# SGU gate jobs moved ahead of the norm, attention output norm moved into the next head, pooling groups in reverse

## The chip, the cores and the metric

One Trainium2 chip, all 8 cores, the same program on each; core b computes batch element b (2048 positions x 1024 channels), and the cores exchange nothing. The metric is the device time of one execution, of the slowest core, in microseconds (us). The engines are TensorE (PE), VectorE (DVE), ScalarE (ACT), GpSimd (POOL) and SyncE (SP); each works through its own queue in the order in which the program emits the instructions, and they wait for one another on semaphores.

## The reference, cut to what matters

Two layers. Each normalises x, projects it to nine pieces, runs three branches on them, gates and merges them, and adds the result to x.

```
for l in range(2):
    h = rms_norm(x, pre_g);  z = h @ w_in
    q, k, v, g_a, p_in, g_b, s_u, s_v, g_c = split(z)
    # attention branch, 4 heads, two softmaxes per head, chunks of 64
    o   = (softmax(q1 k1) - lam * softmax(q2 k2)) v
    y_a = rms_norm(o, subln_g) * (1 - lam_init)        # over the head's 128 channels
    # pooling branch: 4 groups of 128 channels, windows of 2, 4, 8, 16 frames
    y_b = ((trailing_mean(p_in) - p_in) @ pool_w + pool_b) * pool_scale
    # SGU branch: blocks of 128 positions, 4 channel groups
    v_  = layer_norm(gelu(s_v), ln_g, ln_b)            # over all 512 channels
    y_c = gelu(s_u) * (w_s @ v_ + b_s)                 # w_s mixes the 128 positions
    ys  = [y_a, y_b, y_c] * silu([g_a, g_b, g_c])
    out = (sum_n sigmoid(h @ w_merge_n + b_n) * (ys_n @ w_branch_n)) @ w_out
    x   = x + rms_norm(out, post_g)
```

## The kernel before

The whole x of a core (X, 16 tiles of 128 positions) and the normalised, transposed h (HT, bf16, channels on partitions) stay in SBUF. Weights come in blocks through RING, a ring of three slots; a block is loaded when the slot three blocks back is given up by `release_block` (its DMA is issued on GpSimd's queue, L111, and waits there for TensorE's last read of the slot). The order of blocks in a layer is V, GA, QK0 to QK3, PIN, GB, SV, GC, SU, then those of the merge.

A small scheduler (`Sched.op`, called for every instruction) keeps, for each named region, its last writer and its readers since, and lets an engine wait for exactly those. It does not reorder: each engine's queue holds its instructions in the order of emission. A `barrier` between stages makes every engine but TensorE wait for all that the others have been given so far.

A projection (`proj_fm`, L292, and `proj_tm`, L304) is eight matmuls of 128x128 by 128x512 into one PSUM bank, followed by an eviction; the bank comes from a counter `rr["b"]`, which goes up by one for each. A layer runs these stages:

- A: norm, transposes, V projection.
- GA and QK of head 0: the gate g_a goes through Silu into YA.
- Attention, heads 0 to 3, of 72 items each. An item is one pair (256 queries, 128 keys): scores (L462), on diagonal items a mask (L467), exp on ScalarE into PTB (L485), the product with VA (L498). Scores are emitted two items ahead. After the last item of each block of queries VectorE normalises and subtracts into OUN and takes the sum of squares (L505 to L519). Between items stand background jobs: the QK projection of the next head into bank 7 (after items 7, 15, ..., for heads 0 to 2), and the transposes of the head before (`te_job`, two halves of eight tiles, also bank 7, after items 5 and 11). At the end of a head: Sqrt of all 16 sums on ScalarE (L530), reciprocal (L533) and 16 scalings into ONB on VectorE (L536). For head 3 both halves of `te_job` follow at once. A `te_job` (L548, L553) transposes ONB and multiplies it into YA.
- Pooling, groups 0 to 3 (windows 2, 4, 8, 16): PIN projection, copied by ScalarE into PIN; on VectorE one, two, three or four doubling additions over 2048 positions (L596) and a subtraction (L604, L610); meanwhile the GB projection and Silu; then the group's map (L624), ScalarE's scale and bias into TMPB (L628), and GpSimd's product into YB (L631).
- SV projection (L304), Gelu into GV, mean and variance on VectorE (L652 to L656), then Sqrt and reciprocal of all 16 tiles (L660 to L664).
- SGU loop over 16 tiles t: `norm(t+1)` (ScalarE scale and shift into VN, L689; VectorE times ln_g, L692, plus ln_b into VNB, L694), `mix(t)` (four matmuls, L706), VectorE's bias add straight from PSUM into YC (L710), then up to two gate jobs. A gate job is a projection of one channel group by 512 positions, Silu or Gelu into TMPB (two buffers, by the counter's parity, L678), and GpSimd's product into YC (L680). The jobs of 512 positions (four Silu, four Gelu) are queued once their four tiles are in YC, so tiles 0 to 2 have none; what is left runs after the loop.
- C: merge gates (L749), branch products (L766), output projection (L803), post norm and residual.

Of the kernel before, what the change touches and what calls it, by code (L numbers as in the profile page):

```python
# [9 lines left out]
AF = mybir.ActivationFunctionType  # L10
# [125 lines left out]
def build(n_layers=L, stop=None):  # L136
# [44 lines left out]
    def bank(b):  # L181
        return PS[:, b, :]
# [82 lines left out]
    try:  # L265
      for l in range(n_layers):
# [43 lines left out]
          with nc.sbuf_tensor(f"LAMV_{l}", [128, 4, 64], F32) as LAMV, \  # L310
# [132 lines left out]
              for h in range(4):  # L443
# [32 lines left out]
                  for i in range(n_items):  # L476
# [48 lines left out]
                      if te_now and i in (5, 11):  # L525
                          te_now.pop(0)()
                  while bg:
                      bg.pop(0)()
                  chk(f"H{h}_" + str(l))
                  S.op("act", lambda: act.activation(out=ST2[:, 16:32], in_=ST2[:, 0:16], func=AF.Sqrt,  # L530
                                                     scale=1.0 / 128, bias=EPS),
                       reads=[f"oss{t}" for t in range(NT)], writes=["osq"])
                  S.op("dve", lambda: dve.reciprocal(out=ST2[:, 32:48], in_=ST2[:, 16:32]), reads=["osq"],  # L533
                       writes=["orstd"])
                  for t in range(NT):
                      S.op("dve", lambda t=t: dve.tensor_scalar(out=ONB[:, t, :], in0=OUN[:, t, :],  # L536
                                                                scalar1=ST2[:, 32 + t:33 + t], scalar2=None,
                                                                op0=ALU.mult),
                           reads=[f"oun{t}", "orstd"], writes=[f"onb{t}"])
# [18 lines left out]
                  pend_te[:] = [te_job(h, 0), te_job(h, 1)]  # L558
# [8 lines left out]
          with nc.sbuf_tensor(f"YB_{l}", [128, 4, T], BF16) as YB, nc.sbuf_tensor(f"YC_{l}", [128, 4, T], BF16) as YC:  # L567
              with nc.sbuf_tensor(f"PIN_{l}", [128, 16 + T], F32) as PIN, \
# [12 lines left out]
                  for g in range(4):  # L581
# [5 lines left out]
                      if g == 3:  # L587
                          release_block()
# [30 lines left out]
                      if g == 3:  # L619
                          release_block()  # L620
# [15 lines left out]
              with nc.sbuf_tensor(f"LNG_{l}", [128, 3, 512], F32) as LNG, \  # L636
# [22 lines left out]
                  release_block()  # L659
                  S.op("act", lambda: act.activation(out=ST2[:, 32:48], in_=MV[:, :, 1], func=AF.Sqrt, scale=1.0,  # L660
# [7 lines left out]
                  W, wregc = next_block("GC")  # L668
                  Wgc = W[:, 0:4096].rearrange("p (k n) -> p k n", k=8)
                  W, wregu = next_block("SU")  # L670
                  Wsu = W[:, 0:4096].rearrange("p (k n) -> p k n", k=8)
                  jobs = []

                  def gate_job(Wx, wregx, func, c, tb, rel):
                      def job():
                          def ev(b):
                              tbf = rr["b"] % 2
                              S.op("act", lambda: act.activation(out=TMPB[:, tbf, :], in_=bank(b), func=func),  # L678
                                   reads=[bankreg(b)], writes=[f"tmpb{tbf}"])
                              S.op("pool", lambda: pool.tensor_tensor(  # L680
                                  out=YC[:, c, tb * 512:(tb + 1) * 512], in0=YC[:, c, tb * 512:(tb + 1) * 512],
                                  in1=TMPB[:, tbf, :], op=ALU.mult), reads=[f"tmpb{tbf}"], writes=[f"yc{c}_{tb}"])
                          proj_fm(Wx, wregx, c * 128, tb, ev, banks=(4, 5, 6, 7))
                          if rel:
                              release_block()
                      return job
# [11 lines left out]
                  for t in range(NT):  # L698
                      vb = t % 2
                      if t + 1 < NT:  # L700
                          norm(t + 1)
                      b = t % 4

                      def mix(vb=vb, b=b):
                          for g in range(4):
                              ins = pe.matmul(out=PS[:, b, g * 128:(g + 1) * 128], lhsT=VNB[:, vb, g * 128:(g + 1) * 128],  # L706
                                              rhs=SW[:, g, :], start=True, stop=True, skip_group_check=True)
                          return ins
                      S.op("pe", mix, reads=[f"vnb{vb}", "sw"], writes=[bankreg(b)])
                      S.op("dve", lambda b=b, t=t: dve.tensor_tensor(  # L710
                          out=YC[:, :, t * 128:(t + 1) * 128], in0=PS[:, b, :].rearrange("p (g i) -> p g i", g=4),
                          in1=LNG[:, 2, :].rearrange("p (g i) -> p g i", g=4), op=ALU.add),
                          reads=[bankreg(b), "lng2"], writes=[f"yc{c}_{t // 4}" for c in range(4)])
                      if t % 4 == 3:
                          tb = t // 4
                          for c in range(4):
                              jobs.append(gate_job(Wgc, wregc, AF.Silu, c, tb, rel=(tb == 3 and c == 3)))
                          for c in range(4):
                              jobs.append(gate_job(Wsu, wregu, AF.Gelu, c, tb, rel=(tb == 3 and c == 3)))
                      for _ in range(2):  # L720
                          if jobs:
                              jobs.pop(0)()
# [179 lines left out]
```

How the kernel before makes its waits and increments, by code:

```python
    def _wait(self, eng, deps):  # L66
        for k, v in deps.items():
            if k == "pe" and eng == "pe":
                continue
            if self.seen[eng].get(k, 0) >= v:
                continue
            s = self.sem[k] if k in self.sem else self.dsem[k]
            self.E[eng].wait_ge(s, v)
            self.seen[eng][k] = v
# [15 lines left out]
    def op(self, eng, fn, reads=(), writes=()):  # L90
# [5 lines left out]
        ins = fn()  # L96
        self.cnt[eng] += 1
        ins.then_inc(self.sem[eng], 1)
        t = (eng, self.cnt[eng])
# [36 lines left out]
def build(n_layers=L, stop=None):  # L136
# [117 lines left out]
    def chk(tag, **tens):  # L254
        if stop == tag:
            S.barrier(hard=True)
            for name, ap in tens.items():
                d = nc.dram_tensor("dbg_" + name, list(ap.shape), F32, kind="ExternalOutput").ap()
                S.dma("pool", "dbg", d, ap)
            nc.gpsimd.wait_ge(S.dsem["dbg"], S.dcnt["dbg"])
            while open_stacks:
                open_stacks.pop().close()
            raise _Stop()
# [565 lines left out]
                          if last:  # L829
                              S.dma("sp", "out", y_d[t * 128:(t + 1) * 128, :], X[:, t, :], reads=[f"x{t}"])
                      release_block()
                      release_block()
              S.barrier()
              chk("C" + str(l))
    except _Stop:
        S.barrier(hard=True)
        for t in range(NT):
            S.dma("sp", "out", y_d[t * 128:(t + 1) * 128, :], X[:, t, :], reads=[f"x{t}"])
    nc.sync.wait_ge(S.dsem["out"], S.dcnt["out"])
    return nc
```

## Time and profile before

| | us |
|---|---|
| median of the two runs shown (1789.24 to 1793.10) | 1791.17 |
| the profiled execution | 1785.27 |
| its span, first to last instruction, slowest core (core 7) | 1784.2 |
| TensorE busy | 1530.2 (86%) |
| ScalarE busy | 779.5 (44%) |
| VectorE busy | 718.4 (40%) |
| GpSimd busy | 408.5 (23%) |

The spans of the eight cores lie between 1765.8 and 1784.2. A busy share counts every stage alike; which wait matters is read from the chain of waits and the timeline. In rows, `PS` is PSUM, `L498` a line of the kernel, `<-` points from what is written to what is read, and in waits from who waits to whom it waits for.

### The profile page before, as it was taken

Reading aid. Unit: us, or ns where it says so; the run is one execution under the profiler, and the core shown is the slowest. Engines: PE = TensorE matmul, PEld = TensorE weight load, DVE = VectorE, ACT = ScalarE, POOL = GpSimd, SP = SyncE. Lnnn points to the kernel's source line nnn. Section 1 sums busy time; section 2 is a strip of 40 time slices with the busy share of each in tenths; the row PEclk is TensorE's granted clock in tenths of the full one; section 3 lists DMA queues with packets and bytes.
Section 4 is the critical chain, followed back from the end, with each engine's and each line's share of the span. In section 5 each row is a group of like instructions: output and inputs, shape, how many; then the busy total and the mean of one; then the engine's idle time right before and its main releaser. Section 6 shows DMA issues by size and latency. Waiting matters only on the chain.

```text
span 1784.2 us, 28239 instructions; the slowest of 8 cores (1765.8 to 1784.2 us)
## 1 busy us (share of the span) xinstructions
PE 1530.2 (86%) x9248; PEld 803.5 (45%) x9248; DVE 718.4 (40%) x1518; ACT 779.5 (44%) x1352; POOL 408.5 (23%) x361
## 2 busy tenths in 40 slices
PE   0499898897779999999937998998788699999998
PEld 0245565563334444444413455666533344444443
DVE  0523554444456222422354144554444542234224
ACT  0624666673336322422354255666544453233223
POOL 1000000001206533633430000000022263345335
PEclk9999999998989999999967998998898899999999
DMA  9111101100320443253430101101003114446343
GB/s 247 23 24 25 25 2 25 25 2 1 47 46 0 81 75 64 47 107 76 72 56 13 24 13 25 25 2 25 1 1 65 27 22 86 80 74 172 67 71 113
DMA packets 43358, 88.15 MB, mean 49 GB/s; under 512 B 2256, under 2 KB 33744, under 8 KB 39120
## 3 DMA queue, kind: packets, MB, share of 16 engines
q0 software_dynamic: 36592, 65.57, 22.1%
q1 hardware_dynamic: 6624, 20.78, 3.4%
q8 instruction: 78, 1.28, 0.3%
q14 instruction: 64, 0.52, 0.1%
HBM read 143.53 MB, written 8.39 MB: 85 GB/s over the span
## 4 chain that ended last, share of the span: by engine, by line
PE 76%; DVE 11%; ACT 5%; issue 4%; DMA 2%; SPq 1%; POOL 1%; DVEq 0%; ACTq 0%; POOLq 0%
PE PS L749 17%; PE PS L292 16%; PE PS L498 9%; PE PS L766 9%; PE PS L462 7%; PE PS L304 7%; PE PS L803 6%; PE PS L467 2%; ACT JA L340 2%; DMA LAMV<-lam_rep 1%; DVE VNB L694 1%; DVE WA L596 1%; DVE XS L351 1%; DMA RING<-w_c 1%; PE PS L359 1%
## 5 line engine op out<-in xcount | busy, mean ns | idle before, releaser
L292 PE MATMUL PS<-HT,RING 128*128 128x512 bf16 x1792 | 411.9, 387 | 2.7 <-DVE YA L553 2.7
L485 ACT ACTIVATE PTB<-PS 128x512 bf16<-128x512 f32 x576 | 300.7, 573 | 140.7 <-PE PS L462 95.0
L749 PE MATMUL PS<-HT,RING 128*128 128x512 bf16 x1536 | 342.0, 379 | 2.0 <-DMA RING<-w_c 2.0
L753 ACT ACTIVATE GT<-PS,VPP 128x512 bf16<-128x512 f32 x192 | 131.5, 687 | 348.0 <-PE PS L749 348.0
L498 PE MATMUL PS<-VA,PTB 128*128 128x130 bf16 x2176 | 227.6, 228 | 51.4 <-DVE ONB L536 37.0
L292 PEld LDWEIGHTS PS<-HT,RING 128*128 128x128 bf16 x1792 | 174.9, 99 | 205.6 <-issue 18.8
L462 PE MATMUL PS<-QK 128*128 128x256 bf16 (+1 forms) x1152 | 241.1, 278 | 0.0
L749 PEld LDWEIGHTS PS<-HT,RING 128*128 128x128 bf16 x1536 | 150.2, 98 | 183.7 <-issue 2.9
L498 PEld LDWEIGHTS PS<-VA,PTB 128*128 128x128 bf16 x2176 | 155.3, 101 | 102.1 <-issue 76.4
L111 POOL DMA_DIRECT2D RING<-w_in_p x22 | 19.5, 888 | 654.8 <-PE PS L498 361.2
L772 DVE TENSOR_TENSOR M<-PS,GT 128x512 f32<-128x512 f32 x64 | 44.3, 692 | 285.3 <-ACT GT L753 238.4
L778 POOL TENSOR_TENSOR M<-M 128x512 f32<-128x512 f32 x64 | 80.6, 1259 | 255.9 <-DVE M L775 255.9
L359 PE MATMUL PS<-IDENT,XS 128*128 128x128 bf16 x256 | 28.8, 282 | 116.2 <-DVE XS L351 116.2
L304 PE MATMUL PS<-RING,HT 128*128 128x512 bf16 x512 | 124.3, 408 | 0.0
L803 PE MATMUL PS<-RING,MG 128*128 128x512 bf16 x512 | 111.2, 379 | 0.0
L462 PEld LDWEIGHTS PS<-QK 128*128 128x128 bf16 x1152 | 100.5, 101 | 16.6
L680 POOL TENSOR_TENSOR YC<-YC,TMPB 128x512 bf16<-128x512 bf16 x64 | 82.8, 1318 | 74.7 <-ACT TMPB L678 74.7
L784 POOL TENSOR_TENSOR MG<-M 128x512 bf16<-128x512 f32 x64 | 81.0, 1266 | 60.4 <-DVE M L781 60.4
L631 POOL TENSOR_TENSOR YB<-YB,TMPB 128x512 bf16<-128x512 bf16 x32 | 35.9, 1149 | 238.1 <-ACT TMPB L628 238.1
L826 POOL TENSOR_TENSOR X<-X,OT 128x512 f32<-128x512 f32 x64 | 81.0, 1266 | 36.6 <-DVE OT L822 31.7
L304 PEld LDWEIGHTS PS<-RING,HT 128*128 128x128 bf16 x512 | 53.4, 105 | 69.0 <-issue 17.5
L781 DVE TENSOR_TENSOR M<-PS,GT 128x512 f32<-128x512 f32 x64 | 44.3, 692 | 97.1 <-POOL M L778 95.3
(107 smaller groups left out, 1523.0 us busy)
## 6 DMA issues: line engine op xcount, KB each, us to landing
RING<-w_c POOLq DMA_DIRECT2D x32, 1152.0 KB, 9.6
RING<-w_in_p POOLq DMA_DIRECT2D x14, 1024.0 KB, 9.5
X<-x SPq DMA_DIRECT2D x16, 512.0 KB, 14.1
RING<-w_out_p POOLq DMA_DIRECT2D x8, 1024.0 KB, 9.2
y<-X SPq DMA_DIRECT2D x16, 512.0 KB, 2.7
RING<-w_in_p POOLq DMA_DIRECT2D x8, 512.0 KB, 6.3
GREP<-pre_g_rep SPq DMA_DIRECT2D x2, 512.0 KB, 12.6
GREP<-post_g_rep SPq DMA_DIRECT2D x2, 512.0 KB, 5.3
```

Source lines behind the costliest of these rows:

```text
L292: ins = pe.matmul(out=bank(b), lhsT=W[:, k, col0:col0 + 128], rhs=HTb(k, tb), start=(k == 0), stop=(k == 7))
L304: ins = pe.matmul(out=PS[:, b, 0:n], lhsT=HT[:, k, t * 128:(t + 1) * 128], rhs=W[:, k, 0:n], start=(k == 0), stop=(k == 7))
L462: ins = pe.matmul(out=Sb[:, m, c0:256], lhsT=QK[:, hb, 2, kt * 128:(kt + 1) * 128], rhs=QK[:, hb, m, qb * 256 + c0:(qb + 1) * 256], start= ...
L485: S.op("act", lambda: act.activation(out=PTB[:, pb_, :, c0:256], in_=Sb[:, :, c0:256], func=AF.Exp, scale=0.125), reads=[bankreg(sb)], wri ...
L498: ins = pe.matmul(out=Ob[:, a, 0:130], lhsT=PTB[:, pb_, m, j * 128:(j + 1) * 128], rhs=VA[:, kt, h, 0:130], start=(kt == 0 and j == 0), st ...
L680: S.op("pool", lambda: pool.tensor_tensor(out=YC[:, c, tb * 512:(tb + 1) * 512], in0=YC[:, c, tb * 512:(tb + 1) * 512], in1=TMPB[:, tbf, : ...
L749: ins = pe.matmul(out=bank(b), lhsT=W[:, (n * 8 + k) * 128:(n * 8 + k + 1) * 128], rhs=HTb(k, tb), start=(k == 0), stop=(k == 7))
L753: S.op("act", lambda n=n, b=b, gi=gi: act.activation(out=GT[:, gi, n, :], in_=bank(b), func=AF.Sigmoid, bias=pp(l, n * 8 + c)), reads=[ban ...
L766: ins = pe.matmul(out=bank(b), lhsT=W[:, o:o + 128], rhs=Yn[:, k, tb * 512:(tb + 1) * 512], start=(k == 0), stop=(k == 3))
L784: S.op("pool", lambda gi=gi, c=c, tbl=tbl: pool.tensor_tensor(out=MG[:, c, tbl * 512:(tbl + 1) * 512], in0=M0[:, gi, :], in1=M1[:, gi, :], ...
L803: ins = pe.matmul(out=bank(b), lhsT=MG[:, k, tl * 128:(tl + 1) * 128], rhs=Wo[hc][:, k, :], start=(k == 0), stop=(k == 7))
L826: S.op("pool", lambda hc=hc, t=t, ob_=ob_: pool.tensor_tensor(out=X[:, t, hc * 512:(hc + 1) * 512], in0=X[:, t, hc * 512:(hc + 1) * 512], ...
```

## The change

Three parts.

1. The norm at the end of a head (Sqrt, reciprocal, 16 scalings) becomes a job, `norm_job`, which heads 0 to 2 leave to the next head; there it runs after item 3, and the two halves of `te_job` after items 8 and 13 instead of 5 and 11. For head 3 all three run at once at the end, as before.
2. The pooling groups run in the order 3, 2, 1, 0. The two slots are released at the last group as before.
3. In the SGU stage the Silu gate writes YC directly (`gc_job`, no product). The 16 `gc_job`s stand first in the list of jobs and the 16 `su_job`s (Gelu into TMPB, product on GpSimd) after them; eight `gc_job`s are emitted right after the SV projection, ahead of the Sqrt, and the rest two per tile from tile 0. VectorE's bias add now writes TMPB, in the buffer t mod 2, and GpSimd multiplies it into YC.

```
-                      if te_now and i in (5, 11):
+                      if te_now and i in (3, 8, 13):
                           te_now.pop(0)()
...
-                  S.op("act", lambda: act.activation(out=ST2[:, 16:32], in_=ST2[:, 0:16], func=AF.Sqrt, ...
-                  S.op("dve", lambda: dve.reciprocal(out=ST2[:, 32:48], in_=ST2[:, 16:32]), ...
-                  for t in range(NT):
-                      S.op("dve", lambda t=t: dve.tensor_scalar(out=ONB[:, t, :], in0=OUN[:, t, :], ...
+                  def norm_job(h):
+                      def job():
+                          (the same three operations)
+                      return job
...
-                  pend_te[:] = [te_job(h, 0), te_job(h, 1)]
+                  pend_te[:] = [norm_job(h), te_job(h, 0), te_job(h, 1)]
                   if h == 3:
                       for j in pend_te:
                           j()
...
-                  for g in range(4):
+                  for g in (3, 2, 1, 0):
...
-                      if g == 3:
+                      if g == 0:
                           release_block()
...
+                  def gc_job(c, tb, rel):
+                      def job():
+                          def ev(b):
+                              S.op("act", lambda: act.activation(out=YC[:, c, tb * 512:(tb + 1) * 512], in_=bank(b),
+                                                                 func=AF.Silu),
+                                   reads=[bankreg(b)], writes=[f"yc{c}_{tb}"])
+                          proj_fm(Wgc, wregc, c * 128, tb, ev, banks=(4, 5, 6, 7))
+                          if rel:
+                              release_block()
+                      return job
+                  def su_job(c, tb, rel):
+                      def job():
+                          def ev(b):
+                              tbf = rr["b"] % 2
+                              S.op("act", lambda: act.activation(out=TMPB[:, tbf, :], in_=bank(b), func=AF.Gelu),
+                                   reads=[bankreg(b)], writes=[f"tmpb{tbf}"])
+                              S.op("pool", lambda: pool.tensor_tensor(
+                                  out=YC[:, c, tb * 512:(tb + 1) * 512], in0=YC[:, c, tb * 512:(tb + 1) * 512],
+                                  in1=TMPB[:, tbf, :], op=ALU.mult), reads=[f"tmpb{tbf}"], writes=[f"yc{c}_{tb}"])
+                          proj_fm(Wsu, wregu, c * 128, tb, ev, banks=(4, 5, 6, 7))
+                          if rel:
+                              release_block()
+                      return job
+                  jobs = [gc_job(c, tb, rel=(tb == 3 and c == 3)) for tb in range(4) for c in range(4)]
+                  jobs += [su_job(c, tb, rel=(tb == 3 and c == 3)) for tb in range(4) for c in range(4)]
+                  for _ in range(8):
+                      jobs.pop(0)()
                   S.op("act", ... func=AF.Sqrt ...), writes=["ssq"])
...
                       S.op("pe", mix, reads=[f"vnb{vb}", "sw"], writes=[bankreg(b)])
-                      S.op("dve", lambda b=b, t=t: dve.tensor_tensor(
-                          out=YC[:, :, t * 128:(t + 1) * 128], in0=PS[:, b, :].rearrange("p (g i) -> p g i", g=4),
-                          in1=LNG[:, 2, :].rearrange("p (g i) -> p g i", g=4), op=ALU.add),
-                          reads=[bankreg(b), "lng2"], writes=[f"yc{c}_{t // 4}" for c in range(4)])
-                      if t % 4 == 3:
-                          (four Silu and four Gelu gate_jobs of tb = t // 4 are appended to jobs)
+                      S.op("dve", lambda b=b, vb=vb: dve.tensor_tensor(out=TMPB[:, vb, :], in0=bank(b), in1=LNG[:, 2, :],
+                                                                       op=ALU.add),
+                           reads=[bankreg(b), "lng2"], writes=[f"tmpb{vb}"])
+                      S.op("pool", lambda vb=vb, t=t: pool.tensor_tensor(
+                          out=YC[:, :, t * 128:(t + 1) * 128], in0=YC[:, :, t * 128:(t + 1) * 128],
+                          in1=TMPB[:, vb, :].rearrange("p (g i) -> p g i", g=4), op=ALU.mult),
+                          reads=[f"tmpb{vb}"], writes=[f"yc{c}_{t // 4}" for c in range(4)])
                       for _ in range(2):
                           if jobs:
                               jobs.pop(0)()
```

## Rows read from the trace of the kernel before

**Rows 1.** The page: its span, and the chain that ended last, shares by engine.

```profile
span 1784.2 us, 28239 instructions; the slowest of 8 cores (1765.8 to 1784.2 us)
...
PE 76%; DVE 11%; ACT 5%; issue 4%; DMA 2%; SPq 1%; POOL 1%; DVEq 0%; ACTq 0%; POOLq 0%
```

**Rows 2.** Waits: engine and line, what it waited for; us in total, times, longest.

```profile
PE PS L498 <- DVE ONB L536: 37.0, 6, 6.2
...
PE PS L624 <- DVE WA L610: 16.4, 4, 6.5
...
PE PS L624 <- DVE WB L610: 8.6, 2, 4.4
...
PE PS L292 <- DVE YA L553: 2.7, 4, 0.8
```

**Rows 3.** Timeline, step to the second head (161.59: first head); start us, us.

```profile
161.59 5.06 ACT L485 ACTIVATE PTB<-PS 128x512 bf16<-128x512 f32 x10
...
216.62 0.82 PE L462 MATMUL PS<-QK 128*128 128x256 bf16 x6
...
219.94 1.28 ACT L530 ACT_TABLE_LOAD   x1 [3.58 <-DVE JO L519]
...
222.76 1.58 ACT L485 ACTIVATE PTB<-PS 128x512 bf16<-128x512 f32 x3
...
225.64 0.60 ACT L485 ACTIVATE PTB<-PS 128x512 bf16<-128x512 f32 x1 [0.26 <-PE PS L462]
...
234.03 0.69 DVE L429 CAST QK<-PS 64x512 bf16<-64x512 f32 x1
```

**Rows 4.** Windows: stretch, its length, busy us (instructions) by engine; PEclk, DMA share, GB/s.

```profile
223.60:229.40 5.80, 5.79 (x44) 5.12 (x45) 1.54 (x8) 3.72 (x7) 0.00 (x0) 0.50 0.00 0
...
464.20:470.00 5.80, 5.80 (x20) 2.37 (x21) 0.00 (x0) 3.47 (x5) 4.02 (x4) 0.71 0.01 1
...
538.40:583.00 44.60, 41.57 (x225) 19.43 (x224) 29.51 (x33) 27.38 (x40) 30.23 (x23) 1.00 0.00 0
```

**Rows 5.** Chain in order of time: start us, us, engine, tile, line, instructions.

```profile
489.07 29.35 PE PS L304 x128
...
597.00 5.18 PE PS L749 x24
```

**Rows 6.** Timeline, end of the SV projection to the first gate jobs.

```profile
520.25 1.28 ACT L660 ACT_TABLE_LOAD   x1 [1.16 <-DVE MV L656]
...
525.21 0.58 PE L706 MATMUL PS<-SW,VNB 128*128 128x128 bf16 x4 [6.81 <-DVE VNB L694]
...
533.09 5.44 PE L292 MATMUL PS<-HT,RING 128*128 128x512 bf16 x16
```

**Rows 7.** Timeline, one tile of the SGU loop; ACT and DVE only.

```profile
559.02 0.60 ACT L678 ACTIVATE TMPB<-PS 128x512 bf16<-128x512 f32 x1 [1.13 <-PE PS L292]
...
559.51 0.81 ACT L689 ACTIVATE VN<-GV,ST 128x512 f32<-128x512 bf16 x1
...
560.42 1.29 DVE L692 TENSOR_TENSOR VN<-VN,LNG 128x512 f32<-128x512 f32 x1 [0.79 <-ACT VN L689]
...
561.81 0.69 DVE L694 TENSOR_TENSOR VNB<-VN,LNG 128x512 bf16<-128x512 f32 x1
...
562.42 0.68 DVE L710 TENSOR_TENSOR YC<-PS,LNG 128x512 bf16<-128x512 f32 x1
```

**Rows 8.** Timeline, hand-overs between GpSimd and the others; end of SGU, start of C.

```profile
587.48 3.37 POOL L680 TENSOR_TENSOR YC<-YC,TMPB 128x512 bf16<-128x512 bf16 x3 [2.70 <-ACT TMPB L678]
...
588.72 0.60 ACT L678 ACTIVATE TMPB<-PS 128x512 bf16<-128x512 f32 x1 [0.96 <-POOL YC L680]
...
604.09 0.69 DVE L775 TENSOR_TENSOR M<-PS,GT 128x512 f32<-128x512 f32 x1 [0.17 <-PE PS L766]
...
604.94 1.25 POOL L778 TENSOR_TENSOR M<-M 128x512 f32<-128x512 f32 x1 [5.24 <-DVE M L775]
```

**Rows 9.** Groups by line and shape: busy us, mean ns; idle before, releaser.

```profile
L678 ACT ACT_TABLE_LOAD x16 | 20.5, 1283 | 25.1 <-PE PS L292 25.1
```

More of the change, by code:

```diff
@@ L529, in build @@
                   chk(f"H{h}_" + str(l))
[L530 to L534, printed above, removed]
-                  for t in range(NT):
[L536 to L539, printed above, removed]
+                  def norm_job(h):
+                      def job():
+                          S.op("act", lambda: act.activation(out=ST2[:, 16:32], in_=ST2[:, 0:16], func=AF.Sqrt,
+                                                             scale=1.0 / 128, bias=EPS),
+                               reads=[f"oss{t}" for t in range(NT)], writes=["osq"])
+                          S.op("dve", lambda: dve.reciprocal(out=ST2[:, 32:48], in_=ST2[:, 16:32]), reads=["osq"],
+                               writes=["orstd"])
+                          for t in range(NT):
+                              S.op("dve", lambda t=t: dve.tensor_scalar(out=ONB[:, t, :], in0=OUN[:, t, :],
+                                                                        scalar1=ST2[:, 32 + t:33 + t], scalar2=None,
+                                                                        op0=ALU.mult),
+                                   reads=[f"oun{t}", "orstd"], writes=[f"onb{t}"])
+                      return job
                   def te_job(h, half):
@@ L618, in build @@
                           proj_fm(Wg, wregg, g * 128, tb, ev, banks=ALLB)
-                      if g == 3:
+                      if g == 0:
                           release_block()
@@ L659, in build @@
                   release_block()
+                  W, wregc = next_block("GC")
+                  Wgc = W[:, 0:4096].rearrange("p (k n) -> p k n", k=8)
+                  W, wregu = next_block("SU")
+                  Wsu = W[:, 0:4096].rearrange("p (k n) -> p k n", k=8)
+                  def gc_job(c, tb, rel):
[25 more added lines that the diff above has]
+                      jobs.pop(0)()
                   S.op("act", lambda: act.activation(out=ST2[:, 32:48], in_=MV[:, :, 1], func=AF.Sqrt, scale=1.0,
@@ L667, in build @@
                   chk("SV" + str(l), GV=GV[:], MV=MV[:], ST2=ST2[:])
[L668 to L686, printed above, removed]
                   def norm(t):
@@ L709, in build @@
                       S.op("pe", mix, reads=[f"vnb{vb}", "sw"], writes=[bankreg(b)])
-                      S.op("dve", lambda b=b, t=t: dve.tensor_tensor(
-                          out=YC[:, :, t * 128:(t + 1) * 128], in0=PS[:, b, :].rearrange("p (g i) -> p g i", g=4),
-                          in1=LNG[:, 2, :].rearrange("p (g i) -> p g i", g=4), op=ALU.add),
-                          reads=[bankreg(b), "lng2"], writes=[f"yc{c}_{t // 4}" for c in range(4)])
-                      if t % 4 == 3:
[L715 to L719, printed above, removed]
+                      S.op("dve", lambda b=b, vb=vb: dve.tensor_tensor(out=TMPB[:, vb, :], in0=bank(b), in1=LNG[:, 2, :],
[5 more added lines that the diff above has]
+                          reads=[f"tmpb{vb}"], writes=[f"yc{c}_{t // 4}" for c in range(4)])
                       for _ in range(2):
```

## Prediction

> **What bounds the kernel now.** I read the page first, then the chain of waits, then the list of who waited for whom, and then the timeline of the few stretches in which TensorE stands still. TensorE carries 76% of the chain [rows 1], so an edit pays only where TensorE waits today, and costs only where it makes TensorE wait. The list of waits names the places near the change: 37.0 us in six waits at the step from one attention head to the next, 16.4 and 8.6 us in the pooling stage [rows 2], and the start of the SGU stage, where TensorE does nothing from the end of the SV projection at 518.42 (489.07 + 29.35) [rows 5] to the first mix at 525.21 and reaches full work only at 533.09 [rows 6]. From 518.42 to the first matmul of the C stage at 597.00 the SGU part takes 78.6 us [rows 5]. Layer 1 repeats all of this, so each term below is worked for layer 0 and doubled.
>
> **Head change (six times, heads 0 to 2 of both layers).** Before, ScalarE's queue holds Sqrt, which waits for the last sum of squares until 219.94, then loads Exp again, and the first exp of the next head starts at 222.76 [rows 3]. After, the Sqrt stands behind exps 0 to 3. The score tiles for them are issued from 216.62; ten exps take 5.06 us where nothing holds them [rows 3], so four take 2.0, and with half a microsecond for the first score tile they end near 219.2, before 219.94. The Sqrt therefore starts when it did, and exp number 4, not 0, starts at 222.76. Before, exp number 4 started at 225.64 [rows 3]: gain 2.88 each, 17.3 us. TensorE still stands from about 219.6 to 223.5, because the two table loads are now inside the loop; that is near the wait of 4.2 us (8.6 in two [rows 2]) that ended at 464.2, after which the granted clock was 0.71 for 5.8 us [rows 4], so I let the clock fall as it does today (0.50 from 223.6 to 229.4 [rows 4]). If it does not fall, items of 0.72 (2.88 / 4) become items of 0.51 for these 5.8 us, some 1.7 us more each.
>
> The transposes move from items 5 and 11 to 8 and 13. Both they and the background QK projections (items 7, 15, ...) use bank 7. Today the projection at item 7 waits for the YA update, 2.7 us in four waits [rows 2]. After, the transposes at item 8 wait for the two casts of that projection (0.69 each [rows 3], 1.6 with the hand-over) less one item of 0.5: 1.1 each. Four times 0.4 more: 1.7 us lost. The sixteen scalings of ONB move beside exps 4 to 9; VectorE has no other work there before item 7, which is their cover; without it they would push the casts by their own length. **Attention: 15.6 us saved;** lower bound 10 (three items instead of four), upper bound 26 (no clock fall).
>
> **Pooling order.** Each group's chain on VectorE starts at its own PIN copies and ends in its own L624; ahead of it stands only its own GB projection. The waits (16.4 and 8.6 us in six [rows 2]) belong to the groups with 4, 8 and 16 frames, and come in another order but at the same size. The slow clock after the longest one moves from the SV projection to the next group's projections. The two slots are still released after the last group's projections. Nothing ends sooner or later: **0**, within one wait of 6.5 us either way per layer if the shifted slow clock lands badly or well.
>
> **SGU stage, head of it.** After, eight gate jobs stand behind SV: 64 matmuls at 0.216 (24 take 5.18 [rows 5]), 13.8 us. ScalarE's Sqrt stands behind their last Silu, which ends 0.7 later (0.60 [rows 7] and 0.1 of hand-over), at 14.5 (from here times count from 518.42). From that table load to the first mix is 4.96 (520.25 to 525.21 [rows 6]): mix 0 at 19.5. TensorE has stood 5.6 us, so tile 0's two jobs run as the pair at 533.09 did, 5.44 us [rows 6]; tiles 1 to 3 go at TensorE's pace, 3.96 (225 matmuls at 20 a tile in 44.6 us [rows 4]). Mix 4 comes at 37.2.
>
> **SGU stage, tiles 4 to 11: a new ring of waits.** This step decides the case. Before, TMPB's two buffers served the gate jobs alone. Now the bias add writes them too. Per tile the order is: ScalarE normalises t+1, VectorE multiplies, adds (tile t+1), adds the bias of t into TMPB, GpSimd multiplies; then two Gelus write TMPB. Buffer numbers are t mod 2 for the bias, and 1 then 0 for the Gelus (the counter stands at an odd number when the first Gelu is written). So in an even tile the second Gelu, in an odd tile the first, must wait for GpSimd's product of the same tile. Queued behind that Gelu on ScalarE is the normalisation of t+2; behind that, on VectorE, multiply, add, and the bias of t+1; and GpSimd's next product waits for that. One tile must go round before the next begins:
>
> - product's end to Gelu 0.12 (587.48 + 3.37/3 = 588.60, Gelu 588.72 [rows 8])
> - Gelu to normalisation 0.49, to multiply 0.91 [rows 7]
> - multiply to add 1.39 where a GpSimd product holds it (560.42 to 561.81), 0.79 where not (0.69 plus the same 0.10 hand-over); add to bias 0.61 [rows 7]
> - bias to GpSimd's start 0.85 (604.09 to 604.94), product 1.12 [rows 8]
>
> That is 5.49 for an even tile and 0.49 more, 5.98, for an odd one, since there both Gelus stand ahead: 5.7 on average with the multiply held once; 5.1 with nothing held, 6.3 with the add held too. I take 5.7, since the Gelus' two products, 2.2 us long, still run when the multiply comes. TensorE needs 3.7 per tile, so it waits 2 us in each.
>
> Here a page may be weighed. The rows show multiplies of 1.29 beside GpSimd's products and adds of 0.69 free of them [rows 7]. The Trainium skill ("SBUF — State Buffer", section "Who interferes with whom") says that a VectorE instruction with two SBUF inputs and a GpSimd one that reads SBUF exclude each other for the whole instruction. By that rule each may be held for a full product, and the ring could be 6.3 rather than 5.7, which is my upper bound; the rows agree as far as they go.
>
> The product of tile 4 ends near 42.1 (mix 4, then 4.9 through the ring). Eight rounds of 5.7: tile 12's ends at 88.0. No jobs are left for tiles 12 to 15 (8 + 2 x 12 = 32), so the rest is bare: mix 13 precedes that end by 1.9, two more steps of some 3.1 (normalise, held multiply, add) and a mix of 0.5 put the C stage at 92.8. Against 78.6: 14.2 later. TensorE has then been nearly idle, and the first 16 matmuls of C cost 5.44 rather than 3.46 [rows 5, 6]: 2.0. **SGU: 16.2 per layer, 32.4 in all.** Bounds: at TensorE's own pace (3.96 for 5.7) 2 per layer; with the ring at 6.3, 21.
>
> The changed DMA places cost nothing: the GC slot is released at tile 3 and SU at tile 11, both earlier than now, and GpSimd waits in its queue only for a job that has just ended. If that cover went, each release would hold GpSimd for one job, 1.7 us.
>
> **Sum.** -15.6 + 0 + 32.4 = +16.8. The profiled execution took 1785.27 (span 1784.2 [rows 1]); that gives 1802. The median of the runs is 5.9 higher, 1791.17, so I say 1808.
>
> **Rivals.**
>
> 1. *The ring does not close.* If the buffers never hold a Gelu back, tiles 4 to 11 go at 3.96 as today and SGU costs 2 per layer: 1791 - 15.6 + 4 = 1780. For it: today GpSimd's products hold ScalarE for little (588.72 stands among few such [rows 8]). Against: those two buffers had one kind of writer. Chance 0.15.
> 2. *The clock falls inside the ring*, which ends clearly slower. TensorE would stand 2 us in every 5.7. At half clock a tile needs 2 x 3.7 = 7.4, so TensorE becomes the bound: 1.7 x 16 tiles = 27 more, 1835. It decides if the granted clock in tiles 4 to 11 is 0.5 for most of the stretch. For it: 0.71 after a single wait of 4.2 us [rows 4]. Against: 1.00 where the waits are short [rows 4]. Chance 0.12. The Trainium skill ("TensorE: Matmul & The Clock Gate", section "A second HAM failure mode: psum-queue depth-cycling") reports a kernel whose short idles between groups of matmuls kept the clock swinging; no run here shows it yet.
> 3. *The table loads are the gain.* Silu and Gelu alternate eight times per layer today (16 loads, 20.5 us [rows 9]); after, three loads remain of these. If ScalarE bounded the stage, ten loads of 1.28 would come off: 1808 - 13 = 1795. Against: the rows before these loads are ScalarE waiting for TensorE [rows 9]. Chance 0.05. The Trainium skill ("ScalarE: Activation LUTs", section "What ACT_TABLE_LOAD costs") adds a drain, about 2.66 us a switch; by it the time would be 1781.
> 4. *The swap of Sqrt gains nothing:* the loads inside the loop cost what they cost outside, 37.0 us in six waits stay [rows 2]: 1791 + 32 = 1823. Chance 0.06.
>
> **Numbers.** The forecast has 0.62. It and the bounds give 1787 (ring 5.1, no clock fall in attention) to 1822 (ring 6.3, attention at 10). Rival 1 pulls the low end to 1776, and the high end goes to 1830 for a part of rival 2. Two per cent, about what a measurement here can tell from no change, is 36 us: slower than 1827 needs rival 2 or the forecast's tail, 0.15; faster than 1755 needs several errors at once, 0.02; within, 0.83.
>
> **What will show it.** ScalarE's Gelus waiting for GpSimd's YC products, 8 or more per layer, and mixes 5 to 12 apart by 5 to 6.5 us: the ring. Mixes 4 us apart would make me wrong, and so would a C stage that starts within 85 us of SV's end. A clock of 0.5 there means rival 2. In attention, the wait of 6.2 us ahead of the first AV should be gone and one of 3 to 4 us stand at item 4; the three waits ahead of L624 should be as long, in falling order.

## The result and the profile after

The changed kernel takes 1811.17 us (median of 7 runs) against 1789.95 (median of 6): ratio 1.0119, 95% interval [1.0106, 1.0132]. It is 21 us slower; 1808 had been forecast. Some executions fell into a slower state of the chip; the ratios leave them out, so the ratios are what is compared below.

The page of the changed kernel, its span and the shares of the chain that ended last (before: [rows 1]):

```profile
span 1809.6 us, 28171 instructions; the slowest of 8 cores (1798.0 to 1809.6 us)
...
PE 75%; DVE 10%; ACT 5%; issue 4%; DMA 3%; POOL 2%; SPq 1%; DVEq 0%; ACTq 0%; POOLq 0%
```

TensorE's share fell by one point and GpSimd's rose to 2%: something of GpSimd's now ends waits that used to end elsewhere. The list of waits says what (engine and line that waited, for whom, total us, times, longest; before: [rows 2]):

```profile
POOL YC L731 <- DVE TMPB L728: 107.2, 30, 21.4
...
ACT TMPB L683 <- POOL YC L731: 57.9, 16, 4.4
...
PE PS L724 <- DVE VNB L712: 55.2, 20, 6.0
...
PE PS L498 <- ACT PTB L485: 26.2, 18, 3.4
...
PE PS L627 <- DVE WA L613: 16.4, 4, 6.5
...
PE PS L627 <- DVE WB L613: 8.3, 2, 4.2
...
PE PS L551 <- DVE QK L429: 5.5, 4, 1.6
```

Before, the rows of TensorE's mix and of ScalarE waiting for GpSimd's product in this stage read:

```profile
PE PS L706 <- DVE VNB L694: 30.8, 20, 6.8
...
ACT TMPB L678 <- POOL YC L680: 1.6, 2, 1.0
```

Sixteen times, eight per layer, a Gelu (L683) waited for GpSimd's product (L731), 57.9 us in all, where there had been 1.6 us; the product in turn waited for VectorE's bias add (L728). For TensorE this shows at the mix (L724), which waits 55.2 us for its normalised tile instead of 30.8. The six waits of 6.2 us at the steps between heads are gone; waits for ScalarE's exps (L485) have grown from 5.3 us to 26.2 instead. The three pooling waits per layer are as long as they were, 16.4 and 8.3 us. The last row is the conflict at bank 7: 1.4 us each.

Where the stages begin is read from the chain in order of time (start us, us, what): the first two rows are the end of the QK projection and the last head's ONB in layer 0, then the SV projection, which the first gate jobs now follow, and the C stage; the last two repeat the first two in layer 1. The changed kernel:

```profile
118.16 41.44 PE PS L292 x192
...
400.59 2.88 DVE ONB L538 x15
...
484.02 27.63 PE PS L304 x128
...
606.32 7.73 PE PS L764 x24
...
1005.41 41.44 PE PS L292 x192
...
1285.07 2.88 DVE ONB L538 x15
```

The kernel before, the four rows that answer to the attention rows (SV and C: [rows 5]):

```profile
118.55 41.44 PE PS L292 x192
...
407.03 2.88 DVE ONB L536 x15
...
992.38 41.44 PE PS L292 x192
...
1280.78 2.88 DVE ONB L536 x15
```

Attention, from the end of the projections to the last ONB: 240.99 against 247.04 in layer 0 (400.59 less 118.16 + 41.44), 238.22 against 246.96 in layer 1: 14.8 us saved. Pooling and SV together: 111.1 from that ONB to SV's end (484.02 + 27.63 = 511.65) against 111.4: nothing. SGU, from SV's end to the C stage: 94.67 against 78.6 [rows 5], and the first 24 matmuls of C cost 7.73 instead of 5.18 [rows 5]: 18.6 lost in layer 0. In layer 1 the same rows of the two chains give 0.8 us less for pooling and SV, and 94.64 against 77.98 and 7.70 against 5.18, 19.2 lost. In all 37.8 less 14.8 and 1.2 is 21.9; the ratio says 21.

The ring itself, on ScalarE, VectorE and GpSimd of the changed kernel (timeline: start us, us, engine, line, output from input, idle time before and who ended it):

```profile
557.78 1.15 POOL L731 TENSOR_TENSOR YC<-YC,TMPB 128x512 bf16<-128x512 bf16 x1 [2.15 <-DVE TMPB L728]
...
559.02 1.09 ACT L683 ACTIVATE TMPB<-PS 128x512 bf16<-128x512 f32 x2 [4.23 <-POOL YC L731]
...
559.99 0.81 ACT L707 ACTIVATE VN<-GV,ST 128x512 f32<-128x512 bf16 x1
...
560.91 1.66 DVE L710 TENSOR_TENSOR VN<-VN,LNG 128x512 f32<-128x512 f32 x1 [3.33 <-ACT VN L707]
...
562.67 0.69 DVE L712 TENSOR_TENSOR VNB<-VN,LNG 128x512 bf16<-128x512 f32 x1
...
563.28 0.69 DVE L728 TENSOR_TENSOR TMPB<-PS,LNG 128x512 bf16<-128x512 f32 x1
...
564.17 1.15 POOL L731 TENSOR_TENSOR YC<-YC,TMPB 128x512 bf16<-128x512 bf16 x1 [2.15 <-DVE TMPB L728]
...
569.87 1.15 POOL L731 TENSOR_TENSOR YC<-YC,TMPB 128x512 bf16<-128x512 bf16 x1 [2.15 <-DVE TMPB L728]
```

Follow it from one product of a tile's bias add (L731) to that of the next tile; this distance is called the step below. The product of tile 5 (557.78) ends at 558.93; the Gelu behind it starts at 559.02, after 4.23 us of waiting for exactly that. Behind the Gelus stands the normalisation (559.99), behind that the multiply (1.66 us long, held by GpSimd's two other products), the add, the bias, and at 564.17 the next product: 6.39 us. The next step ends at 569.87: 5.70. Odd and even tiles alternate as forecast.

Clocks (window, its length, busy us and instructions of PE, PEld, DVE, ACT, POOL, then the granted clock, DMA share, GB/s): the stretch after the table loads inside a head, a stretch of the last head that is used further down, and tiles 4 to 11.

```profile
223.00:229.00 6.00, 5.90 (x29) 3.70 (x30) 1.73 (x9) 2.73 (x5) 0.00 (x0) 0.50 0.00 0
...
364.00:368.00 4.00, 3.52 (x43) 2.69 (x44) 2.87 (x13) 2.77 (x6) 0.00 (x0) 1.00 0.01 2
...
548.00:590.00 42.00, 31.45 (x154) 13.90 (x152) 18.87 (x22) 15.08 (x24) 25.28 (x22) 0.93 0.16 28
```

The stretch of the last head in the kernel before:

```profile
369.50:373.50 4.00, 4.00 (x34) 3.48 (x35) 2.54 (x12) 2.12 (x4) 0.00 (x0) 0.57 0.01 2
```

### The profile page after: what moved, and what is told of

It is laid out like the page before. It is cut to its first block, busy times and chain, and to the rows that moved or that the text cites. A ratio compares the mean times of both kernels' runs of the same rounds, so it can differ in the third digit from the quotient of the medians.

```text
span 1809.6 us, 28171 instructions; the slowest of 8 cores (1798.0 to 1809.6 us)
## 1 busy us (share of the span) xinstructions
PE 1538.6 (85%) x9248; PEld 797.8 (44%) x9248; DVE 717.2 (40%) x1518; ACT 766.1 (42%) x1342; POOL 400.7 (22%) x361
## 3 DMA queue, kind: packets, MB, share of 16 engines
q8 instruction: 78, 1.28, 0.3%
## 4 chain that ended last, share of the span: by engine, by line
PE 75%; DVE 10%; ACT 5%; issue 4%; DMA 3%; POOL 2%; SPq 1%; DVEq 0%; ACTq 0%; POOLq 0%
PE PS L764 18%; PE PS L292 17%; PE PS L498 9%; PE PS L781 9%; PE PS L462 7%; PE PS L304 6%; PE PS L818 6%; PE PS L467 2%; ACT JA L340 2%; DVE VN L710 1%; DMA RING<-w_c 1%; DMA LAMV<-lam_rep 1%; DVE WA L599 1%; DVE XS L351 1%; PE PS L359 1%
## 5 line engine op out<-in xcount | busy, mean ns | idle before, releaser
L292 PE MATMUL PS<-HT,RING 128*128 128x512 bf16 x1792 | 426.5, 396 | 0.0
L485 ACT ACTIVATE PTB<-PS 128x512 bf16<-128x512 f32 x576 | 299.9, 574 | 144.6 <-PE PS L462 96.1
L764 PE MATMUL PS<-HT,RING 128*128 128x512 bf16 x1536 | 350.2, 385 | 4.6 <-DMA RING<-w_c 4.6
L292 PEld LDWEIGHTS PS<-HT,RING 128*128 128x128 bf16 x1792 | 179.3, 102 | 214.0 <-issue 34.5
L498 PE MATMUL PS<-VA,PTB 128*128 128x130 bf16 x2176 | 221.6, 223 | 38.3 <-ACT PTB L485 26.2
L764 PEld LDWEIGHTS PS<-HT,RING 128*128 128x128 bf16 x1536 | 152.2, 99 | 192.1 <-issue 16.4
L462 PE MATMUL PS<-QK 128*128 128x256 bf16 (+1 forms) x1152 | 235.1, 272 | 0.0
L498 PEld LDWEIGHTS PS<-VA,PTB 128*128 128x128 bf16 x2176 | 149.1, 99 | 89.9 <-issue 67.1
L304 PE MATMUL PS<-RING,HT 128*128 128x512 bf16 x512 | 118.4, 394 | 0.0
L841 POOL TENSOR_TENSOR X<-X,OT 128x512 f32<-128x512 f32 x64 | 81.1, 1267 | 36.6 <-DVE OT L837 32.0
L818 PEld LDWEIGHTS PS<-RING,MG 128*128 128x128 bf16 x512 | 50.0, 98 | 60.5
```

Of the source, the lines that this page charges most:

```text
L292: ins = pe.matmul(out=bank(b), lhsT=W[:, k, col0:col0 + 128], rhs=HTb(k, tb), start=(k == 0), stop=(k == 7))
L304: ins = pe.matmul(out=PS[:, b, 0:n], lhsT=HT[:, k, t * 128:(t + 1) * 128], rhs=W[:, k, 0:n], start=(k == 0), stop=(k == 7))
L462: ins = pe.matmul(out=Sb[:, m, c0:256], lhsT=QK[:, hb, 2, kt * 128:(kt + 1) * 128], rhs=QK[:, hb, m, qb * 256 + c0:(qb + 1) * 256], start= ...
L485: S.op("act", lambda: act.activation(out=PTB[:, pb_, :, c0:256], in_=Sb[:, :, c0:256], func=AF.Exp, scale=0.125), reads=[bankreg(sb)], wri ...
L498: ins = pe.matmul(out=Ob[:, a, 0:130], lhsT=PTB[:, pb_, m, j * 128:(j + 1) * 128], rhs=VA[:, kt, h, 0:130], start=(kt == 0 and j == 0), st ...
L764: ins = pe.matmul(out=bank(b), lhsT=W[:, (n * 8 + k) * 128:(n * 8 + k + 1) * 128], rhs=HTb(k, tb), start=(k == 0), stop=(k == 7))
```

## The experiments

The theory: one part of the change gains about 15 us (attention), one is neutral (pooling), one loses about 37 (SGU), and the loss is a ring through TMPB's two buffers and the in-order queues. The rivals: the loss lies in GpSimd's load and its conflict with VectorE, or in the order of the jobs.

**attn_only**: the head norm alone.

```
-                      if te_now and i in (5, 11):
+                      if te_now and i in (3, 8, 13):
...
-                  pend_te[:] = [te_job(h, 0), te_job(h, 1)]
+                  pend_te[:] = [norm_job(h), te_job(h, 0), te_job(h, 1)]
```

> The kernel before with the first part of the change alone: the head norm as a job after item 3, the transposes after items 8 and 13. My theory: each of the six steps between heads gains about 2.9 us and gives back some of it at bank 7, so 14 to 16 us less than before (ratio 0.991 to 0.993), with a wait of 3.4 us ahead of the fifth exp's product in each step and the clock at 0.5 after it. Rival (the swap of Sqrt gains nothing, only moves the table loads): 0 to 3 us less, ratio 0.998 to 1.000.

Measured: ratio 0.9884 [0.982, 0.9947]. The interval takes in the theory and not the rival; its middle, 21 us, is more than the 14 to 16 expected. By its chain attention takes 240.9 and 237.7 us in the two layers, 15.4 us less than before. The same part inside the changed kernel shows how (timeline of the step to the second head):

```profile
219.54 1.28 ACT L532 ACT_TABLE_LOAD   x1 [0.58 <-DVE JO L519]
...
222.36 1.58 ACT L485 ACTIVATE PTB<-PS 128x512 bf16<-128x512 f32 x3
...
223.10 0.59 PE L498 MATMUL PS<-VA,PTB 128*128 128x130 bf16 x4 [3.40 <-ACT PTB L485]
...
226.06 3.38 PE L292 MATMUL PS<-HT,RING 128*128 128x512 bf16 x8
```

Sqrt's table load starts when it did before (219.94 before, 219.54 here, and this head began 0.4 us earlier), the fifth exp at 222.36, and TensorE waits 3.40 us for it, then runs at half clock: 0.50 in the window above. The background projection (226.06) falls into that and takes 3.38 us, against 1.89 in the kernel before; and the transposes wait 1.64 us for its casts.

**pool_only**: the order of the groups alone.

```
-                  for g in range(4):
+                  for g in (3, 2, 1, 0):
...
-                      if g == 3:
+                      if g == 0:
                           release_block()
... (the same at the second release)
```

> The kernel before with the pooling groups in the order 3, 2, 1, 0 and nothing else. My theory: the same waits in another order, and the same slow clock after them at another place: 0, at most 2 us either way (ratio 0.999 to 1.001). Rival (the first group's long chain meets the slow clock that follows the end of attention and hides part of its wait, or the last group's short one frees the SV projection): 5 to 10 us less, ratio 0.994 to 0.997.

Measured: 0.9982 [0.9935, 1.0029]. The interval holds no change and all of the rival's gain, so the time alone does not decide; the waits do.

```profile
PE PS L624 <- DVE WA L610: 17.2, 4, 6.6
...
PE PS L624 <- DVE WB L610: 8.3, 2, 4.2
```

They are within a microsecond of before in sum [rows 2], and in layer 0 they come in falling order: 6.53, 4.17 and 1.92 us. From the last head's ONB to SV's end are 111.7 and 112.1 us in the two layers, 111.4 and 111.6 before: the rival's 5 to 10 us are not there.

**sgu_only**: the third part alone, as in the diff ahead of the prediction.

> The kernel before with the SGU part alone. My theory (the ring through the two TMPB buffers): the products of tiles 4 to 12 5.5 to 6.4 us apart, the C stage 16 us later after SV's end in each layer and its first matmuls slow: 36 to 38 us more, ratio 1.020 to 1.021. Rival (the loss measured for the whole change sits in the interplay of its parts, such as the clock at the joints): clearly less than 30 us more.

Measured: 1.0218 [1.0165, 1.0271]. SV's end and the start of C in its chain:

```profile
489.49 29.32 PE PS L304 x128
...
613.81 7.85 PE PS L761 x24
```

From 518.81 to 613.81 are 95.0 us, against 94.67 in the whole change, and the mixes of tiles 5 to 13 are 5.15 to 6.40 us apart, as there. The time is a little above the expected 1.020 to 1.021. The three ratios multiply to 1.008; within their intervals they add up to the whole, and the loss is in this part alone.

**own_buffers**: the changed kernel, with the bias add's output in the GV tile that has just been read.

```
-                      S.op("dve", lambda b=b, vb=vb: dve.tensor_tensor(out=TMPB[:, vb, :], in0=bank(b), in1=LNG[:, 2, :],
+                      S.op("dve", lambda b=b, t=t: dve.tensor_tensor(out=GV[:, t, :], in0=bank(b), in1=LNG[:, 2, :],
...
-                          in1=TMPB[:, vb, :].rearrange("p (g i) -> p g i", g=4), op=ALU.mult),
-                          reads=[f"tmpb{vb}"], writes=[f"yc{c}_{t // 4}" for c in range(4)])
+                          in1=GV[:, t, :].rearrange("p (g i) -> p g i", g=4), op=ALU.mult),
+                          reads=[f"gv{t}"], writes=[f"yc{c}_{t // 4}" for c in range(4)])
```

> The changed kernel, but VectorE's bias add writes its sum into the tile of GV that has just been read, and GpSimd's product reads it there, so TMPB's two buffers serve the Gelus alone. Same instructions, same queues, same order. My theory (the shared buffers close the ring): tiles 4 to 11 go at TensorE's pace, 3.7 to 4.0 us instead of 5.9, so the C stage comes 15 to 17 us earlier per layer: 30 to 34 us less than the changed kernel, 1777 to 1781, ratio to before 0.992 to 0.995. Rival A (three GpSimd products per tile, each holding VectorE's multiply or add, set the pace, not the buffers): the products stay over 5 us apart and the ratio to before stays at 1.008 or more. Rival B (the order of the jobs, with four bare tiles at the end and a bare start, is the loss): the ratio falls by less than 0.005.

Measured: 1.0035 [0.9986, 1.0083], against 1.0119 with the shared buffers: some 15 us less, half of what was expected. From mix 0 to the C stage are 65.8 us against 75.3, 9.5 a layer where 15 to 17 were expected. The mixes of tiles 6, 7 and 8, and a window over tiles 5 to 12:

```profile
557.10 0.38 PE L724 MATMUL PS<-SW,VNB 128*128 128x128 bf16 x4 [0.97 <-DVE VNB L712]
...
561.16 0.38 PE L724 MATMUL PS<-SW,VNB 128*128 128x128 bf16 x4 [0.23 <-DVE VNB L712]
...
566.69 0.38 PE L724 MATMUL PS<-SW,VNB 128*128 128x128 bf16 x4 [1.69 <-DVE VNB L712]
```

```profile
553.00:585.00 32.00, 25.99 (x132) 11.53 (x133) 23.34 (x20) 13.05 (x21) 27.22 (x21) 1.00 0.19 33
```

The step fell from 5.9 to 4.8 us (9.59 for two tiles), not to 3.7 to 4.0. So the ring was there and sharing was half of what a tile loses, but my expectation missed by nearly a microsecond a tile, and rival A was partly right: in these tiles the multiply and the add are now both held (1.41 to 1.50 and 1.45 us instead of 0.69), VectorE is busy 23.3 of 32 us and GpSimd 27.2. Rival B fell: the order of the jobs is the same, and the stage is shorter all the same.

**own_four**: own_buffers, and the Gelus get four buffers too, GV tiles 0 to 3, which are free by then.

```
...
-                              S.op("act", lambda: act.activation(out=TMPB[:, tbf, :], in_=bank(b), func=AF.Gelu),
-                                   reads=[bankreg(b)], writes=[f"tmpb{tbf}"])
+                              S.op("act", lambda: act.activation(out=GV[:, c, :], in_=bank(b), func=AF.Gelu),
+                                   reads=[bankreg(b)], writes=[f"gv{c}"])
... (the product reads GV[:, c, :] too)
```

> As own_buffers, and the Gelus too write tiles of GV that are free by then, four in turn instead of TMPB's two. Own buffers brought the tile step from 5.9 to 4.8 us, not to 3.7. Theory 1 (GpSimd's three products of 1.15 and VectorE's two SBUF instructions of about 0.55 exclude each other: 3 x 1.15 + 2 x 0.55 = 4.55): the step stays at 4.5 to 4.8 us, time within 5 us of own_buffers. Rival (the Gelus still wait for two buffers, and the next norm queues behind them): the step falls to 3.7 to 4.0 us, 12 to 16 us less than own_buffers.

Measured: 0.9971 [0.9961, 0.9981]. GpSimd and VectorE in one tile, and the same window as above:

```profile
564.52 1.15 POOL L730 TENSOR_TENSOR YC<-YC,GV 128x512 bf16<-128x512 bf16 x1
...
564.72 1.50 DVE L709 TENSOR_TENSOR VN<-VN,LNG 128x512 f32<-128x512 f32 x1 [0.76 <-ACT VN L706]
...
565.82 2.98 POOL L684 TENSOR_TENSOR YC<-YC,GV 128x512 bf16<-128x512 bf16 x2
...
566.33 1.46 DVE L711 TENSOR_TENSOR VNB<-VN,LNG 128x512 bf16<-128x512 f32 x1
...
568.76 1.15 POOL L730 TENSOR_TENSOR YC<-YC,GV 128x512 bf16<-128x512 bf16 x1
```

```profile
553.00:585.00 32.00, 24.66 (x130) 10.94 (x128) 26.61 (x24) 13.05 (x21) 29.64 (x22) 1.00 0.14 24
```

The step is 4.24 to 4.42 us from product to product (564.52, 568.76, and the next at 573.18), 4.33 on average here and 4.49 over tiles 4 to 12: GpSimd is busy 29.6 of 32 us, so it is the bound now. That is at or a little under theory 1's 4.5 to 4.8, and clear of the rival's 3.7 to 4.0. The two more buffers did bring 0.5 us a tile: from mix 0 to the C stage 62.9 us against 65.8 in own_buffers, 5.8 us for both layers, just over the 5 that I allowed and far from the rival's 12. (The ratios of the two runs are 11 us apart, but the interval of own_buffers alone is 9 us to either side, so the stage decides and not the time.) Taken off in this order, of 2.2 us lost per tile (5.9 less 3.7), 1.1 were TMPB shared with the bias add, 0.5 its two buffers for the Gelus, and 0.6 are left; that these are GpSimd and VectorE in turn is read from the busy times and from the two products that take 2.98 us here instead of 2.25, and no run takes it away by itself.

**bias_first**: shared TMPB kept, the queue order changed.

```
-                      if t + 1 < NT:
-                          norm(t + 1)
                       b = t % 4
...
                           reads=[f"tmpb{vb}"], writes=[f"yc{c}_{t // 4}" for c in range(4)])
+                      if t + 1 < NT:
+                          norm(t + 1)
```

> The changed kernel with its shared TMPB, but norm(t+1) emitted after the product of tile t, so that the bias add of t no longer stands behind the multiply and add of t+1 on VectorE. My theory: the ring needs both the shared buffers and this queue order; with the order changed it spans two tiles, about 3.3 us each, and the limit is GpSimd with VectorE, 4.5 to 4.9 us a tile, as with own buffers: 15 to 22 us less than the changed kernel, ratio to before 1.000 to 1.004. Rival (sharing the buffers alone does it): the step stays at 5.5 us or more and the ratio at 1.010 or more.

Measured: 1.0061 [1.004, 1.0082]. Mixes of tiles 6 and 10 on TensorE:

```profile
558.79 0.38 PE L722 MATMUL PS<-SW,VNB 128*128 128x128 bf16 x4 [1.34 <-DVE VNB L712]
...
578.32 0.38 PE L722 MATMUL PS<-SW,VNB 128*128 128x128 bf16 x4 [0.40 <-DVE VNB L712]
```

19.53 us for four tiles, 4.9 each: the ring needs the shared buffer and this queue order, and moving one call breaks it. The rival's 5.5 us or more did not come. The step is as expected, the time is not: 10 us less than the changed kernel by the ratios instead of 15 to 22. From mix 0 to the C stage are 69.7 us against 75.3, 5.6 a layer: 7.2 gained between the mixes of tiles 5 and 13, and 0.8 given back in the tiles ahead of them and 0.8 in the tiles without jobs at the end, which take 3.7 each instead of 3.3.

**batched**: own_buffers with the jobs in batches of four.

```
-                  jobs = [gc_job(c, tb, rel=(tb == 3 and c == 3)) for tb in range(4) for c in range(4)]
-                  jobs += [su_job(c, tb, rel=(tb == 3 and c == 3)) for tb in range(4) for c in range(4)]
-                  for _ in range(8):
-                      jobs.pop(0)()
...
+                  jobs = GCJ[0] + GCJ[1] + SUJ[0] + GCJ[2] + SUJ[1] + GCJ[3] + SUJ[2] + SUJ[3]
...
                   norm(0)
+                  for _ in range(4):
+                      jobs.pop(0)()
...
-                      for _ in range(2):
+                      for _ in range(2 if t < 12 else 1):
```

> As own_buffers, with the jobs in another order: the Sqrt right after SV, four Silu jobs behind the first norm, then batches of four, Silu and Gelu in turn (two jobs a tile up to tile 11, one after). GpSimd then has two products a tile on average instead of three in a row of eight tiles, TensorE has jobs to the last tile, and nothing stands before mix 0. My theory: the SGU stage comes down to 64 to 68 us from SV's end to the C stage (78.6 before, 94.7 changed), with no slow clock at its end: 1743 to 1758, ratio to before 0.972 to 0.982. Rival (the extra table loads, about seven more of 1.28 us per layer than in the changed kernel, hold ScalarE and with it the norms): 75 us or more for the stage, ratio 0.988 or more.

Measured: 0.9845 [0.9825, 0.9865]. SV, the C stage, and mix 0:

```profile
483.10 27.63 PE PS L304 x128
...
582.28 5.66 PE PS L765 x24
```

```profile
517.47 0.39 PE L725 MATMUL PS<-SW,VNB 128*128 128x128 bf16 x4
```

71.6 us from SV's end (510.73) to C, between my 64 to 68 and the rival's 75, and the ratio too lies between the two. The bare start is gone: mix 0 follows SV by 6.7 us, and these are gate jobs. What I missed is that in a batch of Gelu the multiply and the add are still held beside GpSimd's products (1.57 and 1.46 us ahead of mix 4): mixes 4 and 5 come 4.98 and 4.06 us after the one before, while in a batch of Silu it is 3.67. The table loads are not what holds them: ahead of the two in this stretch ScalarE had been waiting for TensorE, 0.64 and 1.43 us.

**norm_at_7**: attn_only with the norm job behind the background projection.

```
-                      if te_now and i in (3, 8, 13):
+                      if te_now and i in (7, 11, 18):
```

> As attn_only, but the norm job after item 7, right behind a background projection, and the transposes after items 11 and 18. My theory: the projection (1.7 us of TensorE) lies beside ScalarE's two table loads, so TensorE stands 1.5 to 1.9 us instead of 3.4 in the steps into heads 1 and 2, the clock stays up, and 2 to 4 us are saved in each of four steps (head 3 has no projection to cover it): 8 to 16 us less than attn_only, ratio to before 0.980 to 0.985. Rival (the clock falls all the same, and the stall only moves): within 4 us of attn_only.

Measured: 0.9854 [0.9826, 0.9883], 0.003 below attn_only, whose interval takes this in: the time alone does not tell them apart. The step to the second head:

```profile
219.18 1.28 ACT L532 ACT_TABLE_LOAD   x1
...
219.54 1.89 PE L292 MATMUL PS<-HT,RING 128*128 128x512 bf16 x8
...
222.75 0.39 PE L498 MATMUL PS<-VA,PTB 128*128 128x130 bf16 x4 [1.10 <-ACT PTB L485]
```

The projection at 219.54 lies beside ScalarE's table loads; TensorE then waits 1.10 us instead of 3.40, and the granted clock is 1.00 from 219 to 229. By the chains, attention takes 234.2 and 234.7 us against 240.9 and 237.7 in attn_only: 9.7 saved in all, at the low end of the theory and beyond the rival's 4.

**best**: batched and norm_at_7 together.

> The job order and the GV buffer of batched together with the norm job after item 7 of norm_at_7 (pooling in the changed order). Theory: the two parts touch different stages and add: batched stood at 0.9845 of the kernel before, norm_at_7 0.003 below attn_only, so 0.980 to 0.983, about 1755 us, better than before and than the changed kernel. Rival (a gain in one stage is given back in the other, by the clock or by later loads): no better than batched, 0.984 or more.

Measured: 0.9777 [0.9726, 0.9828], faster than the kernel before by 1.7 to 2.7%, and so than the changed one. The parts add, within the interval: 0.9845 less 0.003 is 0.9815, and the rival's 0.984 lies outside.

## Why the prediction was right

The forecast was 1808 us and 1811 were measured. The mechanism is the one forecast, a ring in the SGU stage that costs more than attention gains; that attention came so near is partly luck.

1. *Head change*, forecast 15.6, measured 14.8. Sqrt's start, the fifth exp and the wait of some 3.9 (3.40) came as worked out. The steps can be measured from the 21st exp (L485) of one head to the 21st of the next. Into head 3, where no projection stands, they are 2.87 us shorter in both layers: the forecast's 2.88. Into heads 1 and 2 they are 1.0 and 0.7 us shorter in layer 0, 2.7 and 1.9 in layer 1, 6.4 together where the forecast had 9.8 (four times 2.88 less the 1.7 at bank 7). The wait at bank 7 is 1.4, not 1.1 (5.5 in four), and, not in the sum at all, the projection at item 7 runs at half clock in three of the four (3.3 to 3.4 us, against 1.89 in the fourth and before). What made up for it was not in the sum either: behind its 21st exp, head 3 is 1.5 and 1.2 us shorter. There TensorE waits 1.82 us for VectorE in both kernels; in the one before the clock then fell (0.57 in the window above), in the changed one it did not (1.00). Layer 0 gains 6.1 and layer 1 8.7, and the steps into heads 1 and 2 are where they differ: behind the wait the granted clock is 0.50 and 0.51 over some six us in layer 0, and 0.74 in both steps of layer 1. Why it fell less there stays open.
2. *Pooling order*, forecast 0, measured 0.3 and 0.8 less: the waits kept their sizes. The slow matmuls did move from SV (29.35 [rows 5] to 27.63) to other groups' projections.
3. *Head of the SGU stage*: mix 4 forecast at 37.2 after SV's end, measured 36.6 (548.29); tile 4's product ends at 41.75, forecast 42.1.
4. *The ring*, forecast 5.7, measured 5.94 (products of tiles 4 and 12 at 552.26 and 599.81, eight steps). The mis-sized term is the held instruction of VectorE: from the multiply to the bias 1.39 + 0.61 = 2.00 was taken, and 1.98 to 2.38 were seen, 2.18 on average. In each of the eight steps one instruction was held: in six the multiply (1.27 to 1.66 us), in two the add (1.45), never both. The Trainium skill ("SBUF — State Buffer", section "Who interferes with whom") states that a VectorE instruction with two SBUF inputs contends with a GpSimd instruction that reads SBUF. The trace agrees, with 1.27 to 1.66 us instead of 0.69; the 6.3 that both held would have made did not come, since the other instruction stayed at 0.69.
5. *Tail and slow start of C*, forecast 4.8 after tile 12's product and 2.0, measured 5.4 and 2.55.
6. *Rivals.* The clock in the ring was 0.93, so rival 2 took no hold, though tiles 7 and 11 ran their pairs in 5.2 and 5.3 us rather than 3.6. Rival 3 fell: ten table loads went, 779.5 to 766.1 us of ScalarE, and the stage grew. Rivals 1 and 4 fell with the waits shown above.

The sum was 16.8; the change cost 21. By the chains, the SGU stage with the start of C cost 5.4 more than forecast (37.8 for 32.4), of which the ring's 0.24 in 16 steps is 3.8; attention gained 0.8 less, and pooling and SV 1.2 more.

## What to carry to other kernels

A buffer given to a second writer joins the queues of all its writers and readers: before sharing it, write down for each engine what is queued behind the instruction that will wait, and follow it until it comes back to that instruction; if it does, the round is the new step time. Moving work ahead to fill one hole empties the end, so count what each stretch is left with, GpSimd's share among it. A table load in the middle of a stage makes TensorE wait when its work is emitted only two items ahead, unless other work for TensorE is emitted at the same place (3.40 us against 1.10 here).

## What the runs showed of the hardware

GpSimd's product of 128x512 bf16 takes 1.15 us alone, and up to 1.60 when a VectorE multiply or add of two SBUF tiles falls beside it (own_four). That multiply or add takes 0.69 us alone and mostly 1.28 to 1.68 when it meets a product. VectorE's bias add, which reads one operand from PSUM, stayed at 0.68 to 0.69 us, beside a product too (567.71 in own_four). With both in constant demand (own_four) a round of three products and two such VectorE instructions takes 4.33 us, more than the products alone (3.45) and less than all five one after another (4.83), GpSimd busy 93% of the stretch.

TensorE's granted clock did not follow from the length of a single wait. It stayed at 1.00 in own_buffers with waits of up to 1.7 us in every other tile. In the ring, a wait of 2.35 us was followed by 1.00 in tile 9 (575.4 to 581.0) and by 0.69 in tile 11 (587.2 to 592.7), a wait of 2.55 us by 0.69 in tile 7. In head 3 a wait of 1.82 us was followed by 0.57 in the kernel before and 1.00 in the changed one. After 3.40 us in the heads it was 0.50, the lower level of 1.2 GHz, for six us in layer 0, and 0.74 over a like stretch in layer 1.
